# One decoder layer on one core: the sample's chain of small steps through PSUM, its links and the prompt's batches placed anew

## The diff under test

Small steps of the sample's chain take an operand from PSUM or write to PSUM: the bias rows and the convolution's weights are copied into bank 7 by a new ScalarE function, and the selection's comparison becomes one operation over three picks. The state keys move to the tile of the gates, the state values to the first key buffer, and the first value gathers are issued at earlier units. The tables place the sample's links and the prompt's batches at earlier units, and VectorE's calls are reordered: the taps come later, the sample's taps sooner. Three functions that stood behind the last unit (turned dilated sums, turned sums, the affine step) get places among the units. An exponential on one column is run early on ScalarE.

```diff
-        stk = sb("stk", [P, NG, NS, P], at=kv_at)
-        stv = sb("stv", [P, NG, NS, P], at=raw_at)
+        stk = sb("stk", [P, NG, NS, P], at=gates_at + 4 * T * 4)
+        stv = sb("stv", [P, NG, NS, P], at=kv_at)
...
-        SLOT = [0, 1, 2, 0, 1, 2, 0, 1] + [0] + [1, 0] * 4
+        SLOT = [0, 1, 2, 0, 1, 2, 0, 1] + [2] + [0, 1, 0, 1, 0, 1, 1, 0]
...
-        SCORES_AT = {33: 0, 35: 1, 38.5: 2}
-        EXP_AT = {35: 0, 36: 1, 40: 2}
-        SCALE_AT = {35.5: 0, 37: 1, 40.5: 2}
-        TURN_AT = {36.5: 0, 40: 1, 41.5: 2}
-        VALUES_AT = {37.5: 0, 43: 1}
-        NEW_AT, ROUTE_AT, TURN_SEL_AT, SPREAD_SEL_AT, TURN_MAX_AT, SPREAD_MAX_AT, EXPS_AT = 24, 27, 29, 30, 33, 33.5, 34
-        SUM_AT = {34.5: 0, 35.5: 1, 37: 2, 38: 3, 39.5: 4, 40.5: 5, 42: 6, 44: 7}
-        DIL_AT = 43.5
-        MEAN_CONV_AT, VAR_CONV_AT, DEN_AT = 42.5, 43.5, 44
+        NEW_AT, ROUTE_AT, TURN_SEL_AT, SPREAD_SEL_AT, TURN_MAX_AT, SPREAD_MAX_AT, EXPS_AT = 24, 27, 27.5, 28, 30.5, 31, 31.5
+        PLACE_AT, WARM_EXP_AT, AFFINE_AT = 22, 26, 43.5
+        SCORES_AT = {31.5: 0, 33: 1, 35.5: 2}
+        EXP_AT = {32.5: 0, 34: 1, 37: 2}
+        SCALE_AT = {33.5: 0, 35.5: 1, 37.5: 2}
+        TURN_AT = {34: 0, 37: 1, 38.5: 2}
+        VALUES_AT = {35: 0, 39.5: 1}
+        SUM_AT = {32.5: 0, 33.5: 1, 34.5: 2, 36: 3, 37.5: 4, 38: 5, 40: 6, 41: 7}
+        DIL_AT, TURN_DIL_AT, TURN_SUM_AT = 39, 41.5, 42.5
+        MEAN_CONV_AT, VAR_CONV_AT, DEN_AT = 40.5, 42, 43
...
-        KV_AT = {2: 0, 3: 1, 5: 2, 10: 3, 13: 4, 16: 5, 18: 6, 21: 7, 25: 8, 28: 9, 31: 10, 36: 11, 37: 12, 38: 13, 39: 14,
-                 41: 15, 42: 16}
+        KV_AT = {2: 0, 3: 1, 5: 2, 10: 3, 13: 4, 16: 5, 18: 6, 21: 7, 23: 8, 25: 9, 28: 10, 34: 11, 35: 12, 36: 13, 38: 14,
+                 40: 15, 41: 16}
...
-                    if c == BR0:
-                        sp.wait_ge(pvd_done, 1)
...
-                    sp.wait_ge(z_done, 39)
+                    sp.wait_ge(pvm_done, 5)
                     for g, (w, dil) in enumerate(GROUPS):
                         src = state[g][1].rearrange("l n (i d) h e -> i d (l n) (h e)", d=dil)
                         sp.dma_start(stv[:, g], src[:, 0]).then_inc(sv_in, 16)
...
+                elif s == IT_SK:
+                    pool.wait_ge(kred_done, 6)
+                elif n in (0, 1):
+                    pool.wait_ge(kred_done, 7 + n)
+                elif n in (2, 3, 4, 5):
+                    pool.wait_ge(pvm_done, n - 1)
+                elif n == 6:
+                    pool.wait_ge(pvm_done, 6)
+                elif n == 7:
+                    pool.wait_ge(pvd_done, 1)
...
+            def place_rows():
+
+                sc.wait_ge(qn_done, len(QK))
+                sc.copy(ps[:, 7, 0:64], bias[:, 0:64])
+                sc.copy(ps[:, 7, 64:64 + KC * TAPS], param[:, POFF["conv_w"][0]:POFF["conv_w"][1]]).then_inc(rows_placed, 1)
...
-                step(v.scalar_tensor_tensor(sm[:, :, :], sm[:, :, :], s_m, rows_n(0, 64), ALU.mult, ALU.add))
+                v.wait_ge(rows_placed, 1)
+                step(v.scalar_tensor_tensor(sm[:, :, :], sm[:, :, :], s_m,
+                                            ps[:, 7, 0:64].unsqueeze(1).broadcast_to([P, NS, 64]), ALU.mult, ALU.add))
...
-                v.tensor_scalar(selb[:, :], selb[:, :], -NEG, NEG, ALU.mult, ALU.add).then_inc(sel_ready, 1)
+                topf, same, some = ps[0:32, 3, 392:400], ps[0:32, 3, 400:424], ps[0:32, 3, 424:432]
+                step(v.tensor_copy(topf, topi[:, :]))
+                step(v.tensor_tensor(same.rearrange("p (k b) -> p k b", b=NB), topf[:, 0:TOPK].unsqueeze(2).broadcast_to([32, TOPK, NB]),
+                                     cst("iota", 32).unsqueeze(1).broadcast_to([32, TOPK, NB]), ALU.is_equal))
+                step(v.tensor_reduce(some, same.rearrange("p (k b) -> p b k", b=NB), AX.X, ALU.add))
+                v.tensor_scalar(selb[:, :], some, -NEG, NEG, ALU.mult, ALU.add).then_inc(sel_ready, 1)
...
-                v.tensor_scalar(dg[:, :], ident[0:64, 0:64], mm[:, :], None, ALU.mult).then_inc(dg_ready, 1)
+                v.tensor_tensor(dg[:, :], ident[0:64, 0:64], mm.broadcast_to([64, 64]), ALU.mult).then_inc(dg_ready, 1)
...
-            score_state(0, 3)
-            taps(0, 2)
+            score_state(0, 1)
             select_blocks()
+            score_state(1, 3)
+            selection_row()
+            cache_maxima()
             score_state(3, 6)
-            selection_row()
-            taps(2, 3)
             score_state(6, NS)
-            cache_maxima()
             state_logits()
-            taps(3, 6)
+            sample_taps()
             spread_maxima()
-            taps(6, 7)
+            taps(0, 1)
             subtract_maxima()
             prompt_logits(0)
-            taps(7, 9)
+            taps(1, 3)
             prompt_logits(1)
             prompt_probs(0)
             sample_sums()
-            taps(9, 13)
+            taps(3, 13)
             prompt_probs(1)
-            taps(13, 25)
+            taps(13, 23)
             prompt_logits(2)
-            taps(25, 29)
+            taps(23, 25)
             prompt_probs(2)
-            taps(29, TAPS)
-            sample_taps()
+            taps(25, TAPS)
             conv_center()
             conv_scale()
             sample_denominators()
             outputs_dilated()
+            outputs_moba()
             conv_swish()
-            outputs_moba()
```

More of the change, by code:

```diff
@@ L230, in build_layer @@
         topi = sb("topi", [32, 8], U32)
-        topf = sb("topf", [32, 8])
         selb = sb("selb", [32, NB])
@@ L234, in build_layer @@
         mc = sb("mc", [P, 64])
-        mm = sb("mm", [64, 1])
         dg = sb("dg", [64, 64])
@@ L305, in build_layer @@
         new_prod, new_ready, new_dot, new_read = sem("new_prod"), sem("new_ready"), sem("new_dot"), sem("new_read")
-        route_ready, route_dot, sel_ready, sel_turned, selT_ready, sel_spread, sel_read = (sem(n) for n in (
-            "route_ready", "route_dot", "sel_ready", "sel_turned", "selT_ready", "sel_spread", "sel_read"))
+        rows_placed, route_ready, route_dot, sel_ready, sel_turned, selT_ready, sel_spread, sel_read = (sem(n) for n in (
+            "rows_placed", "route_ready", "route_dot", "sel_ready", "sel_turned", "selT_ready", "sel_spread", "sel_read"))
         mc_ready, mc_turned, dg_ready, max_spread, sub_ready, exp_done, sum_ready, den_dot, den_read = (
@@ L646, in load_kv @@
             def load_kv(s):
+                n = s - IT_V
                 if s == 2:
@@ L650, in load_kv @@
                     pool.wait_ge(x_scaled, 3)
-                elif 3 <= s <= 7:
+                elif 3 <= s < NS:
                     pool.wait_ge(kred_done, s - 2)
[L653 to L656, removed]
+                elif s == IT_SK:
[8 more added lines that the diff above has]
+                    pool.wait_ge(pvd_done, 1)
                 if s == IT_SK:
@@ L937, in conv_mean @@
                 pe.wait_ge(conv_done, 1)
+                for c in range(KC):
+                    pe.wait_ge(conv_step[c], TAPS)
                 for t in range(KC):
@@ L951, in scores @@
                     pe.wait_ge(mc_ready, 2)
+                    pe.wait_ge(conv_done, 1)
                     pe.wait_ge(qn_done, len(QK))
@@ L1075, in extras @@
                     values_dilated()
+                if at == TURN_DIL_AT:
+                    turn_dilated()
+                if at == TURN_SUM_AT:
+                    turn_sums(1)
                 if at == MEAN_CONV_AT:
@@ L1085, in _ @@
                 extras(j)
-            turn_dilated()
-            turn_sums(1)
             for i in range(KD):
@@ L1223, in take @@
                     sc.wait_ge(kred_done, 6)
+                if j == U_G + KD + 4:
+                    sc.wait_ge(kred_done, NS + 1)
                 if j < 15:
@@ L1356, in _ @@
                         outputs_out(VALUES_AT[at])
+                    if at == PLACE_AT:
+                        place_rows()
+                    if at == WARM_EXP_AT:
+                        sc.activation(ssx[:, 7:8], cst("eps"), ACT.Exp)
                     if at == EXPS_AT:
@@ L1368, in _ @@
                         conv_deviation()
-            conv_affine()
+                    if at == AFFINE_AT:
+                        conv_affine()
             def high_merged(i):
@@ L1555, in sample_taps @@
                 v.wait_ge(u_ready, 1)
-                w = param[:, POFF["conv_w"][0]:POFF["conv_w"][1]].rearrange("p (c k) -> p c k", c=KC)
+                v.wait_ge(rows_placed, 1)
+                w = ps[:, 7, 64:64 + KC * TAPS].rearrange("p (c k) -> p c k", c=KC)
                 for c in range(KC):
                     step(v.tensor_tensor(usx[:, c], usx[:, c], w[:, c:c + 1, :].broadcast_to([P, NS, TAPS]), ALU.mult))
-                taken = ps[:, 2, 0:KC * NS].rearrange("p (c n) -> p c n", c=KC)
+                taken = ps[:, 7, 160:160 + KC * NS].rearrange("p (c n) -> p c n", c=KC)
```

(8 more changed lines are left out.)

## The program it belongs to

```python
def _sample_layer(x, conv_buf, dil_bufs, cache_k, cache_v, layer, page_table, lw, rel_bias):
    u, dq, dk, dv, mq, mk, mv, gates = _project(x, ng, wi, bg, dqn, dkn, mqn, mkn)
    br_conv = _conv_branch(jnp.concatenate([conv_buf, u], axis=1), cw, cb, lg, lb, wco)
    for g, (win, dil) in enumerate(DIL_GROUPS):
        o, l = _dilated_group_sample(...)       # softmax over states of group g and the new token
    br_dil = _combine_dilated(outs, lses, wdo)
    mo = _moba_sample(mq, mk, mv, cache_k, cache_v, layer, page_table, ...)  # top 3 of 8 blocks
    x = x + _merge(gates, br_conv, br_dil, mo @ wmo, wo)
    return x + jnp.square(jax.nn.relu(_rmsnorm(x, nf) @ w1)) @ w2
```

## Baseline

| what | us |
|---|---|
| median of 3 runs | 481.93 (481.81 to 482.45) |
| profiled execution, its own time | 479.24 |
| span of its profile | 477.3 |
| TensorE busy | 447.4 (94%) |
| VectorE busy | 317.0 (66%) |
| ScalarE busy | 239.0 (50%) |
| GpSimd busy | 178.7 (37%) |

### Its profile

The page is one execution under the profiler, slowest core; times in us unless marked ns, Lnnn a source line. Parts: engine busy times, 40 slices in busy tenths (PEclk is TensorE's granted clock), DMA queues, the critical chain, the costliest instruction groups (busy, mean ns, idle before and its releaser), DMA issues.

```text
span 477.3 us, 9279 instructions
## 1 busy us (share of the span) xinstructions
PE 447.4 (94%) x3657; PEld 415.4 (87%) x3657; DVE 317.0 (66%) x422; ACT 239.0 (50%) x436; POOL 178.7 (37%) x131
## 2 busy tenths in 40 slices
PE   6999999999697799799599989999999999999997
PEld 5889989999596577678487989999999999999996
DVE  4239989999986476551487688777777744444440
ACT  7653645465544687373732565444444533243430
POOL 6694978689989648440320630000000000000000
PEclk9799999999889899999799999999999999999999
DMA  9999799969994389982912997989899999598800
GB/s 260 342 384 397 285 346 379 354 242 354 382 380 165 129 356 336 382 316 77 378 57 74 396 356 244 329 266 355 239 338 253 319 270 314 157 329 271 213 11 23
DMA packets 88234, 131.95 MB, mean 276 GB/s; under 512 B 2758, under 2 KB 84076, under 8 KB 85620
## 3 DMA queue, kind: packets, MB, share of 16 engines
q1 hardware_dynamic: 84445, 95.03, 62.0%
q0 software_dynamic: 3216, 35.99, 19.0%
q10 hardware_dynamic: 543, 0.51, 0.4%
HBM read 129.14 MB, written 24.74 MB: 322 GB/s over the span
## 4 chain that ended last, share of the span: by engine, by line
PE 69%; DVE 11%; POOL 6%; issue 6%; ACT 4%; DMA 3%; SPq 0%; POOLq 0%; ACTq 0%; DVEq 0%
PE ps L1101 39%; PE ps L779 11%; PE ps L784 6%; DMA el<-bias_rows 3%; POOL ca L697 3%; DVE kv L1518 3%; POOL rawlo L670 2%; DVE sm L1522 2%; PE ps L1021 2%; PE ps L924 1%; PE ps L1016 1%; ACT el L1324 1%; PE ps L754 1%; PE ps L976 1%; PE ps L1014 1%
## 5 line engine op out<-in xcount | busy, mean ns | idle before, releaser
L670 POOL TENSOR_TENSOR rawlo<-raw,whi 128x1024 fp32r<-128x1024 f32 x48 | 114.5, 2388 | 50.3 <-ACT whi L1190 49.8
L779 PE MATMUL ps<-acts,whi 128*128 128x264 f32 x848 | 119.3, 294 | 0.9 <-DVE acts L1805 0.9
L779 PEld LDWEIGHTS ps<-acts,whi 128*128 128x128 f32 x848 | 110.3, 194 | 5.7 <-issue 3.4
L1824 DVE TENSOR_TENSOR ws<-fraw,ws 128x1024 fp32r<-128x1024 f32 x64 | 78.1, 1220 | 40.2 <-ACT ws L1398 40.2
L1101 PE MATMUL ps<-as,ws 128*128 128x264 f32 x768 | 94.7, 284 | 0.0
L1101 PEld LDWEIGHTS ps<-as,ws 128*128 128x128 f32 x768 | 93.3, 188 | 0.2
L1101 PE MATMUL ps<-hs,ws 128*128 128x264 f32 x768 | 93.1, 284 | 0.0
L1101 PEld LDWEIGHTS ps<-hs,ws 128*128 128x128 f32 x768 | 92.9, 188 | 0.1
L784 PE MATMUL ps<-acts,rawlo 128*128 128x264 f32 x384 | 57.3, 292 | 2.2 <-POOL rawlo L670 2.2
L1398 ACT CAST ws<-fraw 128x1024 fp32r<-128x1024 f32 x32 | 33.5, 1047 | 50.6 <-PE ps L1101 45.5
L784 PEld LDWEIGHTS ps<-acts,rawlo 128*128 128x128 f32 x384 | 50.7, 192 | 6.6 <-issue 3.7
(11 more groups left out here) (248 smaller groups left out, 484.7 us busy)
## 6 DMA issues: line engine op xcount, KB each, us to landing
fraw<-in_w_ff SPq DMA_DIRECT2D x32, 1024.0 KB, 8.9
raw<-in_w_in SPq DMA_DIRECT2D x14, 1536.0 KB, 11.3
out_dk_s<-in_state_dil_k SPq DMA_DIRECT2D x8, 1023.5 KB
out_dv_s<-in_state_dil_v SPq DMA_DIRECT2D x8, 1023.5 KB
el<-bias_rows SPq DMA_DIRECT2D x4, 512.0 KB, 8.8
out_dk_s<-in_state_dil_k SPq DMA_DIRECT2D x8, 255.5 KB
out_dv_s<-in_state_dil_v SPq DMA_DIRECT2D x8, 255.5 KB
raw<-in_w_in SPq DMA_DIRECT2D x3, 512.0 KB, 8.5
```

The lines of the kernel that those rows point to most:

```text
L670: pool.tensor_tensor(raw_unit(u, True), raw_unit(u), whi[u % WR][:, :, :].bitcast(F32), ALU.subtract).then_inc(wlo_ready, 1)
L779: pe.matmul(out, whi[u % WR][:, k], acts[a][:, k], start=k + a == 0, stop=False)
L1824: v.tensor_tensor(ws[1][u % 4][:, :, :], (weights2 if second else weights1)(s, u % 2), ws[0][u % 4][:, :, :].bitcast(F32), ALU.subtract).t ...
```

## Expected

TensorE was taken to bound the stretch before the feed-forward part, its work there unchanged. 6 us (sample's chain) plus 5 (tail) less 4 (transfers) made 7 us, hence 475.0 us, range 468.5 to 481.5.

## Timing with the edit

Run time went up by 1.0%.

The kernel became slower: 485.28 us (median; 484.04 to 487.96) against 480.87 us for the kernel before beside it, a ratio of 1.0101 with a 95% interval of 1.0075 to 1.0126. The profiled execution took 485.2 us, its span is 483.3 us, 6.0 us more than before. TensorE is busy 448.5 us (447.4 before), so nearly 5 us of the 6 are idle time.

The account below looks back on a forecast made before the run.

Parts of the forecast that it names:

- the sample's chain: Before the state queries' spreads and first sum over gathered values: stalls of 3.22 and 4.23 us go; about 6 us back.
- the tail: Before the branch outputs: the 5.57 us stall goes almost wholly, 5 us, as the convolution's mean and variance move up.
- The transfers: Third batch's bias rows (13.74 us) and state values (14.8 us) with the last gather behind them: 4 us lost for both.
- Cover by work: Second batch's transposes, waiting for the bias rows' logits, stand only about 10 us of TensorE work behind the rows.
- The way to slower: Bias rows, state values and last gather each wait in full: 14 us lost against 11 gained, 485 us; slower given 0.11.

## Looking back

### Why the prediction was wrong

The forecast was 475.0 us, 7 us faster (6 us from the sample's chain, 5 us from the tail, 4 us lost to later transfers); measured were 485.3 us, 1.0% slower. The main cause is the load of the third batch's bias rows (two of 512 KB). The change moves the first batch's outputs, whose end sets that load free, to an earlier unit, so that the load is issued 1.4 us behind the last 1.5 MB chunk of the projection's weights on the same queue, where before it came 18.8 us behind. It landed after 18.72 us instead of 13.74, and TensorE, which had 10.5 us of work to do meanwhile, stood 11.33 us (2.94 before) and then ran 2.7 us longer at half clock. With the rows issued ahead of that chunk instead of behind it, and nothing else changed, they landed after 8.74 us, the stall was 1.39 us, and the kernel took 472.8 us.

- *The transfers, charged with 4 us for the bias rows and the state values together.* This step failed. I saw that only some 10 us of work stood behind the load, and that was so (10.5 us). But by my own row, 13.74 us of load and 2.4 us of logits behind it, less the 10.5 us, already made 5 to 6 us; and I took the 13.74 us over as if a load's length went with it, without asking what stands ahead of it on its queue at its new time. Measured: 14.0 us with the slow matmuls, 11 us more than the 2.94 us in the kernel before. The state values, the other half of the charge, cost 1.05 us.
- *Cover by work.* I weighed the load against the TensorE work placed behind its issue, as if more such work would shorten the wait by its length. With the waiting transposes placed a unit later, the stall fell to 6.4 us, but 3.2 and 1.7 us more appeared behind it, the dilated values started at the same time (206.29 against 206.61 us) and the kernel took 487.2 us. The landing starts a chain through VectorE and ScalarE; TensorE work placed in front of its first wait does not shorten it. With the rows loaded some 30 us sooner into a tile of their own, the stall was gone and the kernel took 469.6 us.
- *The tail, 5 us: the stall before the branch outputs goes almost wholly.* It did shrink, from 5.57 to 1.76 us. But it had covered something: in it the first output weights landed, whose load is issued when the last unit ends. Before, the branches began 8.6 us behind that issue, and GpSimd had made two of the three low parts (235.03 to 239.69 us) when VectorE's additions began at 239.79. After, with the stall shorter and the last sums moved ahead of the last unit, the branches began 1.7 us behind it; the 7.4 us of GpSimd work fell on the second merge, whose additions took 2.31 and 2.47 us instead of 0.43; TensorE stood 4.20 us in the branches and ran at low clock behind it. With the additions reading one operand from PSUM the stall was 0.20 us and the kernel took 479.2 us, 6.1 us less; the same edit in the kernel before gained nothing (482.4 us beside 479.9). That GpSimd's work came late because of that load is read from the timelines; no run issued the load sooner.
- *The sample's chain, 6 us.* Right in kind, a little too large: the stalls of TensorE between 100 and 160 us were 9.6 us before (0.88, 3.22, 1.30, 4.23) and the first batch's transposes 1.14; they are 2.16, 1.82 and 3.10 us after, so 3.7 us less; the matmuls at low clock behind these stalls cost about 4.1 us more than at full clock before and 2.8 after, so some 5 us in all. The last step of the selection, 2.28 us through SBUF, took 0.15 with its input in PSUM.
- *The way to slower.* I named it: rows, state values and last gather waiting in full, one after another, 485 us. That the time fits is luck, for the mechanism fits only in its first part: TensorE waited long for the rows alone, and the rest of the loss was the merge.

With both costs away (the rows ahead of the chunk, the additions reading PSUM) the kernel took 465.9 us, 14 us (2.9%) less than the kernel before: what the change moved was worth more than I forecast, and two side effects hid it. About 1.5 us of the 14 are more than the change alone: the stall before the second batch's transposes, 2.94 us in the kernel before, was 1.42.

The Trainium skill, "DMA: Bandwidth & Descriptors", section "Queues, rings and completion order", says that each DMA engine takes the descriptors of one issuing engine's ring in their order. The traces agree: the rows behind the chunk took 15.5 us (median of the two) and the chunk 11.4; ahead of it 8.1, and the chunk 18.7.

The Trainium skill, "SBUF — State Buffer", section "SBUF: two separate sides", says that a VectorE operation with two SBUF inputs and a GpSimd operation that reads SBUF lock each other out of a shared pair of ports for a whole instruction. The traces agree: the additions took 2.31 and 2.47 us beside GpSimd's work with both inputs in SBUF, 0.43 us beside it with one in PSUM.

### What to carry to other kernels

When a change lets a transfer start sooner, look up what its queue issued just before the new time, and price it with that in front: here 1.4 us behind a 1.5 MB transfer meant a loss, 1 us ahead of it a gain. A small load that many steps hang on belongs ahead of a large one that is needed late. And before a stall is counted as a gain, look at what other engines do in it: here it was the time in which weights landed, so that most of GpSimd's work on them was done before VectorE's additions began.

### What the runs showed of the hardware

What I had not expected is how little it took to swap the fates of two transfers: issued 1 us apart, in one order the 1 MB of rows took 18.72 us and in the other 8.74, with the total of bytes the same. And a stall can cost more than its length: behind the 11.33 us the granted clock was 0.50, and the next 16 transposes and 16 matmuls took 2.7 us more; behind the 4.20 us in the branches the next 12 matmuls took 5.5 us instead of 2.7. It need not: the stall of 3.1 us before the first batch's transposes stands in the profile of every run of the changed kernel, and behind it 16 transposes took 3.29 us in the kernel after, 3.62 with the rows issued ahead of the chunk, but 1.96 with both edits. The program is the same up to there in the last two.
